# A first sweep taken weight by weight in its first four chunks, with loads held back, stores reordered and PSUM banks dealt by least recent use

## The chip, the cores and the metric

The kernel runs on the 8 NeuronCores of one Trainium2 chip, one batch element of 4096 x 1024 on each core; the cores exchange nothing but share the chip's memory. The metric is device time in microseconds of the slowest core. TensorE is PE in the profile, VectorE DVE, ScalarE ACT, GpSimd POOL, SyncE SP; SP issues most DMAs, on a hardware queue, and POOL issues those that cast float32 to bfloat16, on a software queue.

## The reference, cut to what matters

```python
h = rmsnorm(x, g_pre_mix)                      # (4096, 1024) on a core
q, k, v, g, u, sv, a_ret, a_sgu = split(h @ w_in)
q, k = rotary(q), rotary(k) * 128 ** -0.5      # 4 heads of 128; v: 4 heads of 256
# retention by chunks of 128, a scan forward and one backward, own decays per head
kv[n] = k[n].T @ (v[n] * zeta);  state = decay * state + kv[n]
o = intra(q, k, v) + (q * xi) @ state
y_ret = (layernorm(o) * silu(g)) @ w_ret_o
y_sgu = (gelu(u) * (w_spatial @ layernorm(gelu(sv)) + b)) @ w_sgu_o
x1 = x + rmsnorm((sig(a_ret) * y_ret + sig(a_sgu) * y_sgu) @ w_out, g_post_mix)
y = x1 + rmsnorm(conv_gated_mlp(rmsnorm(x1, g_pre_ffn)), g_post_ffn)   # D_FF 2816
```

## The kernel before

The program of a core has three parts. The first is a **backward sweep** over 32 chunks of 128 positions, last chunk first; r counts them. For chunk r, ACT squares the loaded rows (`square`, L1001) and scales them by the root that POOL makes (`normed`, L1007); PE transposes them (`htrans`, L729), DVE writes them to hT (`ht`, L1222). PE then multiplies by the key weights (`K`), by the two halves of the value weights (`V`), adds kz and v into the backward state (`B`, L736) and multiplies by the two blocks of the spatial unit's weights (`SV`). The helper L715 records all of K, V and SV. DVE rotates the keys (L1295 to L1298), POOL makes kc and kz (L1554 to L1556), ACT copies the values out (L1060), DVE updates the state R (`r_update`, L1270) and ACT copies it (`rbf_copy`, L1019). ACT's gelu of SV (`gating`, L1014), DVE's statistics and `z_write` (L1241) give z. `LAG` is the number of chunks by which SV trails. h, k, v, the state (rb) and z go to scratch in memory for the second part.

The second part is the **mixing**, 8 stages of 512 positions: q, gates, the forward state, the spatial unit and the output projection. The third part is the feed-forward network.

Every engine runs its instructions in the written order, and semaphores join them. Three things set the order around the change:

- **The start.** The key weights `wk_` and the value weights `wv_` come in over POOL's software queue, followed by the first two SV blocks (`to_wbuf`). SP asks at once for the first six row loads (`load_x`, NX = 6 buffers) and for the constants. PE waits for `d_kv[0]` (keys) and then for `d_kv[1]` (both DMAs of the values, split by rows of the weight) inside chunk 0.
- **SP's queue in the sweep.** In iteration r it asks for rows r+6, then stores h (every fourth chunk), k and v of chunk r, then the state of r-2, then z of r-4. z has two buffers: `z_write(m)` waits on DVE until the store of z m-2 has landed.
- **PSUM banks.** A table made while the program is built (`place`) gives each product a bank and the release that its first matmul must wait for. In the sweep all 8 banks go round. In the mixing, fixed groups go round each by themselves: 0 to 3 and 0 to 2 for the gates, (4, 5) or (4, 5, 3) for scores (S), forward state (F), spatial products (SP) and transposes (YT), 6 and 7 for O.

Of the kernel before, what the change touches and what calls it, by code (L numbers as in the profile page):

```python
# [32 lines left out]
CAST_R = [2, 5, 8, 11, 14, 17, 20, 23, 26, 29]  # L33
NSV = 2
LAG = 2
# [14 lines left out]
def build_nc():  # L50
# [46 lines left out]
    with ExitStack() as cm:  # L97
# [23 lines left out]
        d_dc = sem("d_dc")  # L121
# [53 lines left out]
        with ExitStack() as p2:  # L175
# [77 lines left out]
            d_x, d_cs, d_kv, d_wc, d_w = sems("d_x", NX), sems("d_cs", 2), sems("d_kv", 2), sems("d_wc", NW), sems("d_w", NW)  # L253
# [107 lines left out]

            for r in range(2):
                place(('H', r), ALL, v_hT, r + 1)
            for r in range(NCHUNK):
# [3 lines left out]
                for n in range(2):  # L368
                    place(('V', r, n), ALL, a_v, 2 * r + n + 1)
                if r > 0:  # L370
                    for hp in range(2):
                        place(('B', r - 1, hp), ALL, v_R, kv_val(r - 1, hp))
                if r == 2:
                    place(('W',), ALL, s_vset, 4)
                if r == 5:
                    place(('W1',), ALL, s_vset, 5)
                for m in range(r - LAG, r - LAG + 1 if r < NCHUNK - 1 else NCHUNK):
                    for n in range(2):
                        if m >= 0:
                            place(('SV', m, n), ALL, a_gs, 2 * m + n + 1)  # L380
            for j in range(NST + 1):
                for h in range(4):
                    if j < NST:
                        place(('Q', j, h), BIG, v_qm, 4 * j + h + 1)
                        place(('KT', j, h), SMALL, a_kt, 4 * j + h + 1)
                        place(('U', j, h), BIG, a_u, 8 * j + h + 1)
                if j > 0:
                    for c in range(CPS):
                        for n in range(2):
                            place(('WO', j - 1, c, n), BIG if j < NST else (4, 5, 6, 7), v_x1,  # L390
# [3 lines left out]
                for b in range(4, 8):  # L394
                    place(('U', j, b), BIG, a_u, 8 * j + b + 1)
                for t in range(-1, 24):
                    if 0 <= t < 8:
                        place(('G', j, t), GBANKS, v_g, 8 * j + t + 1)
                    elif 8 <= t < 16:
                        place(('AR', j, t - 8), ABANKS, a_tr, 8 * j + t - 8 + 1)  # L400
                    elif t >= 16:
                        place(('AS', j, t - 16), ABANKS, a_ts, 8 * j + t - 16 + 1)
# [1335 lines left out]
```

## Time and profile before

| what | us |
|---|---|
| median of 3 runs | 2257.88 |
| the 3 runs | 2248.96, 2257.88, 2501.31 |
| profiled execution, its own time | 2246.62 |
| its span on the slowest core (core 6) | 2245.1 |
| spans of the 8 cores | 2226.5 to 2245.1 |
| PE busy, share of the span | 2165.7 (96%) |
| DVE / ACT / POOL busy | 1475.2 / 982.5 / 937.9 |

PE is the engine that is nearly always busy, so its idle stretches are what can be won. The page gives the whole span in 40 slices: PE's first slice is 2 tenths busy, the others 9 or more. The DMA line is at 8 or 9 tenths through the sweep and falls to 0 or 1 in the feed-forward part. In the chain of waits, `DMA z_scr<-kT` holds 4% and `DMA T<-w_in` (the key and value weights) 2% of the span.

### The profile page before, as it was taken

How to read it: one execution, taken by the hardware profiler on the slowest of the kernel's cores; microseconds unless marked ns; L12 is line 12 of the kernel's file. 1: busy time of each engine (PE TensorE's matmuls, PEld its weight loads, DVE VectorE, ACT ScalarE, POOL GpSimd, SP SyncE). 2: the span in 40 equal slices, each digit the busy share in tenths (PEclk: the TensorE clock that was granted, in tenths of full speed). 3: DMA queues.
4: the chain of work that ended last, by engine and by line, in shares of the span. 5: the costliest groups of instructions: out<-in, count | busy, mean ns of one | idle time of the engine just before them, and what ended most of it. 6: DMA issues, size and time to landing. Idle time of an engine off the chain costs nothing.

```text
span 2245.1 us, 36567 instructions; the slowest of 8 cores (2226.5 to 2245.1 us)
## 1 busy us (share of the span) xinstructions
PE 2165.7 (96%) x11390; PEld 1080.2 (48%) x11605; DVE 1475.2 (66%) x3137; ACT 982.5 (44%) x1689; POOL 937.9 (42%) x1640
## 2 busy tenths in 40 slices
PE   2999899999999999999999999999999999999998
PEld 1454444545454545454545567444444444444443
DVE  1675667555555646464646478787888888788773
ACT  2695553424241414242424456545455455554442
POOL 2444444343534343434333344444444444444443
PEclk9999999999999999999999999999999999999999
DMA  9989987989999888989656880011111111111102
GB/s 186 229 212 220 229 189 158 216 295 209 282 231 271 218 275 211 275 221 257 228 186 223 279 304 21 37 57 57 57 57 57 57 57 57 57 44 51 33 34 85
DMA packets 113002, 360.50 MB, mean 161 GB/s; under 512 B 9904, under 2 KB 43824, under 8 KB 91952
## 3 DMA queue, kind: packets, MB, share of 16 engines
q1 hardware_dynamic: 78576, 319.83, 44.2%
q0 software_dynamic: 34240, 38.31, 13.1%
q8 instruction: 102, 1.67, 0.3%
q14 instruction: 84, 0.69, 0.1%
HBM read 325.89 MB, written 100.40 MB: 190 GB/s over the span
## 4 chain that ended last, share of the span: by engine, by line
PE 89%; DMA 6%; DVE 2%; issue 1%; POOL 1%; ACT 1%; SPq 0%; DVEq 0%; ACTq 0%; POOLq 0%
PE pb L722 32%; PE pb L772 25%; PE pb L802 13%; PE pb L715 12%; DMA z_scr<-kT 4%; DMA T<-w_in 2%; PE pb L729 1%; PE pb L736 1%; PE pb L915 1%; PE pb L932 1%; PE pb L754 1%; PE pb L918 1%; PE pb L921 1%; DVE acc L1343 0%; PE pb L784 0%
## 5 line engine op out<-in xcount | busy, mean ns | idle before, releaser
L772 PE MATMUL pb<-HB,WUP 128*128 128x512 bf16 (+1 forms) x3117 | 660.6, 355 | 6.4 <-DVE acc L1346 3.6
L722 PE MATMUL pb<-hT,wbuf 128*128 128x512 bf16 x2237 | 521.1, 379 | 3.5
L1670 POOL TENSOR_TENSOR actT<-acc 128x128 bf16<-128x128 f32 x704 | 300.0, 458 | 469.9 <-DVE acc L1359 422.5
L772 PEld LDWEIGHTS pb<-HB,WUP 128*128 128x128 bf16 x3168 | 308.7, 98 | 308.9 <-issue 5.7
L1085 ACT ACTIVATE acc<-pb,cb,cw 128x512 f32<-128x512 f32 x352 | 272.6, 775 | 396.5 <-PE pb L772 391.6
L802 PE MATMUL pb<-WDN,actT 128*128 128x512 bf16 x1334 | 340.5, 379 | 1.6
L722 PEld LDWEIGHTS pb<-hT,wbuf 128*128 128x128 bf16 x2304 | 219.5, 98 | 232.0 <-issue 0.6
L1357 DVE SCALAR_TENSOR_TENSOR acc<-pb,cw,acc 128x510 f32<-128x510 f32 x308 | 230.6, 749 | 1.6
L1353 DVE SCALAR_TENSOR_TENSOR acc<-pb,cw,acc 128x511 f32<-128x511 f32 x308 | 228.0, 740 | 0.0
L802 PEld LDWEIGHTS pb<-WDN,actT 128*128 128x128 bf16 x1364 | 131.7, 97 | 156.3
L1352 DVE SCALAR_TENSOR_TENSOR acc<-edge,cw,acc 128x1 f32<-128x1 f32 x308 | 98.0, 318 | 157.8 <-ACT acc L1085 157.6
L1636 POOL TENSOR_TENSOR sg<-tmp 128x512 bf16<-128x512 f32 x64 | 81.0, 1265 | 216.9 <-DVE tmp L1447 216.9
L1270 DVE SCALAR_TENSOR_TENSOR R<-R,dc,pb 128x256 f32<-128x256 f32 x240 | 100.4, 476 | 46.6 <-PE pb L736 46.5
L1096 ACT ACTIVATE kT<-pb 128x512 bf16<-128x512 bf16 x32 | 19.1, 597 | 239.5 <-PE pb L729 239.5
L722 PE MATMUL pb<-T,wbuf 128*128 128x512 bf16 x504 | 120.6, 379 | 2.8 <-ACT T L1143 2.3
L722 PE MATMUL pb<-yr,wbuf 128*128 128x512 bf16 x499 | 120.2, 379 | 0.7
L1090 ACT ACTIVATE acc<-acc 128x512 f32<-128x512 f32 x176 | 109.3, 621 | 17.5 <-DVE acc L1346 10.3
L715 PE MATMUL pb<-T,yr 128*128 128x512 bf16 x369 | 88.9, 399 | 27.6 <-DMA T<-w_in 21.4
L715 PE MATMUL pb<-wbuf,sg 128*128 128x512 bf16 x499 | 111.1, 379 | 0.7
L1615 POOL TENSOR_SCALAR smr<-mv 128x4 f32<-128x4 f32 x32 | 6.1, 191 | 236.5 <-DVE mv L1417 236.5
L1445 DVE SCALAR_TENSOR_TENSOR tmp<-T,pb 128x512 f32<-128x512 bf16 x64 | 44.0, 688 | 88.9 <-PE pb L722 88.5
L715 PE MATMUL pb<-T,hT 128*128 128x512 bf16 x368 | 84.3, 384 | 5.2 <-DVE tmp L1298 4.4
(162 smaller groups left out, 2923.8 us busy)
## 6 DMA issues: line engine op xcount, KB each, us to landing
wbuf<-wblk SPq DMA_DIRECT2D x117, 1024.0 KB, 8.8
xb<-x_scr SPq DMA_DIRECT2D x62, 512.0 KB, 4.1
out<-xb SPq DMA_DIRECT2D x31, 512.0 KB, 2.6
sg<-x SPq DMA_DIRECT2D x22, 512.0 KB, 12.8
wup_b<-w_up POOLq DMA_DIRECT2D x11, 1024.0 KB, 22.8
WUP<-wup_b SPq DMA_DIRECT2D x11, 1024.0 KB, 15.3
xr<-x SPq DMA_DIRECT2D x16, 512.0 KB, 7.5
yr<-x SPq DMA_DIRECT2D x16, 512.0 KB, 11.9
```

The source lines that it names most:

```text
L715: ins = e.matmul(bank(*key), lhsT=lhs[:, kb, c * 128:(c + 1) * 128], rhs=w[:, kb, :], start=(kb == 0), stop=(kb == 7))
L722: ins = e.matmul(bank(*key), lhsT=w[:, kb, (b % 4) * 128:(b % 4) * 128 + 128], rhs=rhs[:, kb, :], start=(kb == 0), stop=(kb == 7))
L772: ins = e.matmul(up_pair(K)[:, t * 512:t * 512 + 258] if j == 0 else up_bank(K), lhsT=WUP[ch // 4][:, kb, (ch % 4) * 128:(ch % 4) * 128 + ...
L802: ins = e.matmul(banks[4 + 2 * (P % 2) + n], lhsT=actT[:, q, :], rhs=WDN[:, jj, n * 512:(n + 1) * 512], start=(jj == 0), stop=(jj == NJ - 1))
L1085: act(out=acc[2 * (p % 2) + half][:], in_=u, func=AF.Identity, bias=cb[:, ch:ch + 1], scale=cw[:, ch, tap:tap + 1])._wait_ge(f_up, K + 1). ...
L1090: act(out=a[:], in_=a[:], func=AF.Gelu_apprx_tanh)._wait_ge(f_cv, 4 * p + 2).then_inc(f_ga, 1)
L1270: stt(out=R32[:, h, :], in0=R32[:, h, :], scalar=dc[:, d0 + h:d0 + h + 1], in1=src, op0=ALU.mult, op1=ALU.add).then_inc(v_R, 1)
L1352: stt(out=a[:, 0:1], in0=was[:, ch, 1:2], scalar=cw[:, ch, 1:2], in1=a[:, 0:1], op0=ALU.mult, op1=ALU.add)
L1353: stt(out=a[:, 1:512], in0=u[:, 0:511], scalar=cw[:, ch, 1:2], in1=a[:, 1:512], op0=ALU.mult, op1=ALU.add).then_inc(f_cv, 1)
L1357: stt(out=a[:, 2:512], in0=u[:, 0:510], scalar=cw[:, ch, 0:1], in1=a[:, 2:512], op0=ALU.mult, op1=ALU.add)._wait_ge(f_cv, 2 * K + 1)
L1636: tt(out=mT[:, b, :], in0=tmp[2 * (b % 2)][:], in1=tmp[2 * (b % 2) + 1][:], op=ALU.add)._wait_ge(v_m2, n + 1).then_inc(g_m, 1)
L1670: ins = tt(out=actT[:, slot[j, i, c4][0], :], in0=acc[2 * (p % 2)][:, c4 // 2, r], in1=acc[2 * (p % 2) + 1][:, c4 // 2, r], op=ALU.mult)
```

## The change

It has four parts.

1. **Chunks 0 to 3 weight by weight.** PE does K of four chunks, then the first value half of four chunks, then the second; the value weights are now split by columns, with a semaphore for each half. ACT, DVE and POOL are written to match. `LAG` is 5 instead of 2, and the casts of later weights move by two chunks.
2. **Loads held back.** SP waits for the key weights before it asks for rows 2 to 4, for the first value half before rows 5 and 6, for the second before row 7; the constants are asked for later still.
3. **Order of stores.** In iteration r the state of r-2 and z of r-7 go out ahead of h, k and v.
4. **Banks.** `place` takes the bank that was dealt longest ago; in the mixing all but O's share banks 0 to 5 or all 8.

```diff
-CAST_R = [2, 5, 8, 11, 14, 17, 20, 23, 26, 29]
+CAST_R = [4, 7, 10, 13, 16, 19, 22, 25, 28, 30]
-LAG = 2
+LAG = 5
@@ the table of banks
-            ALL, BIG, SMALL = tuple(range(8)), (0, 1, 2, 3, 6, 7), (4, 5)
-            GBANKS, ABANKS, SMALL3 = (0, 1, 2, 3), (0, 1, 2), (4, 5, 3)
+            ALL, LOW, HIGH, ENDS = tuple(range(8)), (0, 1, 2, 3, 4, 5), (6, 7), (0, 1, 2, 3, 6, 7)
             def place(key, of, done, value):
-                n = turn.get(of, 0)
-                turn[of] = n + 1
-                b = of[n % len(of)]
+                b = min(of, key=lambda b: (turn.get(b, -1), b))
+                turn[b] = len(plan)
                 plan[key] = (b, last[b])
                 last[b] = (done, value)
...
-                        place(('G', j, t), GBANKS, v_g, 8 * j + t + 1)
+                        place(('G', j, t), LOW, v_g, 8 * j + t + 1)
...
-                        place(('S', i), few, v_PT, i + 1)
+                        place(('S', i), LOW, v_PT, i + 1)
...
-                place(('SO', j, b), BIG, v_m1, 8 * j + b + 1)
+                place(('SO', j, b), SRB, v_m1, 8 * j + b + 1)
@@ SP
-                for q in range(2, NX):
-                    load_x(q)
-                e.dma_start(out=dcs, in_=dconst[:, :, :]).then_inc(d_dc, 16)
+                e.wait_ge(d_kv[0], 16)
+                load_x(2)
+                load_x(3)
+                load_x(4)
+                e.wait_ge(d_kv[1], 16)
+                load_x(5)
+                load_x(6)
+                e.wait_ge(d_kv[2], 16)
+                load_x(7)
                 load_cs(1)
...
+                    if r >= 2:
+                        store_rb(r - 2)
+                    if r >= LAG + 2:
+                        store_z(r - LAG - 2)
                     if r % CPS == 2 and s > 0:
                         ... h
                     if s > 0:
                         ... k, v
-                    if r >= 2:
-                        store_rb(r - 2)
-                    if r >= LAG + 2:
-                        store_z(r - LAG - 2)
@@ PE
+                e.wait_ge(d_kv[0], 16)
+                for r in range(4):
+                    key_mm(r)
+                    if r < 2:
+                        htrans(r + 2)
+                e.wait_ge(d_kv[1], 16)
+                for r in range(4):
+                    value_mm(r, 0)
+                htrans(4)
+                e.wait_ge(d_kv[2], 16)
+                for r in range(4):
+                    value_mm(r, 1)
+                    if r > 0:
+                        back_mm(r - 1)
+                htrans(5)
+                for r in range(4, NCHUNK):
...
@@ ACT
+                for r in range(4):
+                    value(r, 1)
+                    if r >= 2:
+                        rbf_copy(r - 2, rst[r - 2])
+                square(6)
+                normed(6)
+                rbf_copy(2, rst[2])
+                square(7)
@@ POOL
-                    e.dma_start(out=wv_[:, 4 * n:4 * n + 4, :], in_=w_in[n * 512:(n + 1) * 512, 1024:2048].rearrange(
-                        "(kb p) c -> p kb c", p=128)).then_inc(d_kv[1], 16)
+                    e.dma_start(out=wv_[:, :, n * 512:(n + 1) * 512], in_=w_in[:, 1024 + n * 512:1536 + n * 512].rearrange(
+                        "(kb p) c -> p kb c", p=128)).then_inc(d_kv[1 + n], 16)
```

The first place is PE's queue from the start of the program. L729 is the transpose of a chunk's rows (8 matmuls a chunk), L715 keys and values (8 a product), L736 the backward state. Before:

```order
L729 MATMUL pb<-identb,on 128x128 x24
L715 MATMUL pb<-T,yr 128x512 x24
L729 MATMUL pb<-identb,on 128x128 x8
L715 MATMUL pb<-T,yr 128x512 x24
L736 MATMUL pb<-v,kz 128x256 x4
```

And now (the helpers stand at L758, L744 and L765):

```order
L758 MATMUL pb<-identb,on 128x128 x16
L744 MATMUL pb<-T,yr 128x512 x8
L758 MATMUL pb<-identb,on 128x128 x8
L744 MATMUL pb<-T,yr 128x512 x8
L758 MATMUL pb<-identb,on 128x128 x8
L744 MATMUL pb<-T,yr 128x512 x48
L758 MATMUL pb<-identb,on 128x128 x8
L744 MATMUL pb<-T,yr 128x512 x16
L765 MATMUL pb<-v,kz 128x256 x4
```

The six products after the third L758 are two of keys and four of the first value half; chunk 2's transpose now stands between the keys of chunks 0 and 1.

The second place is ACT's queue where the second value half is copied out. L1099 copies values, L1067 the state, L1049 and L1055 are square and normed of the next rows:

```order
L1099 ACTIVATE v<-pb 128x512 [waits p_v] x3
L1067 ACTIVATE Rbf<-R 128x512 [waits v_R] x2
L1099 ACTIVATE v<-pb 128x512 [waits p_v]
L1067 ACTIVATE Rbf<-R 128x512 [waits v_R] x2
L1049 ACTIVATE junk,ss<-sg 128x1024 [waits a_sq,d_x0]
L1055 ACTIVATE on<-sg,ss 128x1024 [waits p_ht,g_rs]
L1067 ACTIVATE rbc<-R 128x512 [waits v_R] x2
L1049 ACTIVATE junk,ss<-sg 128x1024 [waits a_sq,d_x1]
```

The rows of chunk 6 (L1049, L1055) now come behind two copies of the state.

The third place is SP's queue in one iteration of the sweep with an h store. Before:

```order
L464 DMA sg<-x 128x1024 [waits a_xn]
L505 DMA h_scr<-hT 128x4096 [waits v_hT]
L508 DMA k_scr<-kc 128x512 [waits g_rot]
L510 DMA v_scr<-v 128x1024 [waits a_v]
L473 DMA rb_scr<-Rbf 128x1024 [waits a_rb]
L479 DMA z_scr<-kT 128x1024 [waits v_z]
```

And now:

```order
L481 DMA uT<-x 128x1024 [waits a_xn]
L490 DMA rb_scr<-Rbf 128x1024 [waits a_rb]
L496 DMA z_scr<-kT 128x1024 [waits v_z]
L536 DMA h_scr<-yr 128x4096 [waits v_hT]
L539 DMA k_scr<-kc 128x512 [waits g_rot]
L541 DMA v_scr<-v 128x1024 [waits a_v]
```

State and z no longer stand behind the waits for the rotated keys and the copied values of the same iteration.

## Rows read from the trace of the kernel before

**Rows 1.** PE's timeline: start us, us, operation, idle before; start, one chunk, sweep's end

```profile
24.01 3.57 PE L715 MATMUL pb<-T,yr 128*128 128x512 bf16 x8 [1.67 <-DMA T<-w_in]
47.33 6.38 PE L715 MATMUL pb<-T,yr 128*128 128x512 bf16 x16 [19.75 <-DMA T<-w_in]
...
155.50 0.61 PE L729 MATMUL pb<-identb,on 128*128 128x128 bf16 x8
...
161.57 3.62 PE L715 MATMUL pb<-wbuf,yr 128*128 128x512 bf16 x16
165.02 0.61 PE L729 MATMUL pb<-identb,on 128*128 128x128 bf16 x8
...
364.72 1.89 PE L722 MATMUL pb<-hT,wbuf 128*128 128x512 bf16 x8
```

**Rows 2.** The weights' tile T over 0 to 120 us: issues, and issue to landing

```profile
L1512 POOL DMA_DIRECT2D T<-w_in x2: 747/752/757, 3.3 to 4.0; - x2
L1510 POOL DMA_DIRECT2D T<-w_in x1: 922/922/922, 2.4 to 2.4; - x1
...
DMA to landing us min/median/max: 21.5/35.0/43.2
```

**Rows 3.** SP's queue (packets, MB, engine share) in 0:12, 12:24, 24:36, 36:47.3 us

```profile
q1 hardware_dynamic: 788, 1.22, 36.2%
...
q1 hardware_dynamic: 729, 2.45, 59.3%
...
q1 hardware_dynamic: 453, 1.14, 39.4%
...
q1 hardware_dynamic: 756, 0.85, 30.9%
```

**Rows 4.** Timelines of ACT, POOL and DVE at the start: the steps between rows and transpose

```profile
5.30 1.06 ACT L1001 ACTIVATE junk<-sg 128x1024 bf16<-128x1024 f32 x1 [2.96 <-DMA sg<-x]
...
13.06 1.13 ACT L1007 ACTIVATE on<-sg,ss 128x1024 bf16<-128x1024 f32 x1
...
13.52 0.55 POOL L1537 TENSOR_TENSOR ss<-ss,mhalf 128x1 f32<-128x1 f32 x1
...
60.45 1.29 ACT L1019 ACTIVATE Rbf<-R 128x512 bf16<-128x512 f32 x2 [0.48 <-DVE R L1268]
...
65.73 1.66 DVE L1270 SCALAR_TENSOR_TENSOR R<-R,dc,pb 128x256 f32<-128x256 f32 x4 [1.17 <-PE pb L736]
```

**Rows 5.** Waits of PE, then of DVE, 66 to 366 us: total us, times, longest

```profile
PE pb L715 <- DVE tmp L1298: 9.8, 4, 4.4
...
DVE kT L1241 <- DMA z_scr<-kT: 44.4, 11, 7.8
```

**Rows 6.** The chain that ended last, 150 to 300 us, and DVE's z_write behind it

```profile
155.67 0.45 PE pb L729 x8
...
161.29 0.45 PE pb L736 x4
...
164.64 16.09 DMA z_scr<-kT
...
185.91 16.13 DMA z_scr<-kT
...
229.00 19.68 DMA z_scr<-kT
...
180.82 0.81 DVE L1241 TENSOR_SCALAR kT<-gsv,mv,sms 128x1024 bf16<-128x1024 f32 x1 [4.41 <-DMA z_scr<-kT]
```

**Rows 7.** A window: its length, busy of five engines, PE clock, DMA share, GB/s

```profile
200.00:250.00 50.00, 43.23 (x228) 21.28 (x229) 26.13 (x55) 21.44 (x36) 16.54 (x29) 0.97 1.09 229
```

**Rows 8.** Waits of PE in the mixing, 366 to 1304 us

```profile
PE pb L722 <- ACT T L1143: 2.3, 3, 0.8
PE pb L736 <- DVE PT L1401: 0.6, 1, 0.6
PE pb L932 <- DVE tmp L1423: 0.4, 2, 0.2
```

**Rows 9.** PE's timeline in the mixing, stage 0: scores, then forward state

```profile
396.95 0.39 PE L891 MATMUL pb<-qT,kT 128*128 128x128 bf16 x4
397.33 0.38 PE L736 MATMUL pb<-v,kz 128*128 128x256 bf16 x2
```

More of the change, by code:

```diff
@@ L519, in sync_prog @@
                 store_rb(KV0 - 1)
+                for m in range(NCHUNK - LAG - 2, NCHUNK):
+                    store_z(m)
                 asked = [NW - NSV]
@@ L1020, in rbf_copy @@
                             func=AF.Identity)._wait_ge(v_R, kv_val(m, hp)).then_inc(a_rb, 1)
-                for q in range(4):
-                    square(q)
-                    if q > 0:
-                        normed(q - 1)
+                square(0)
                 e.wait_ge(d_const, 16 * 3)
@@ L1033, in scalar_prog @@
                 ins.then_inc(s_aset, 1)
+                normed(0)
+                for q in range(1, 4):
+                    square(q)
+                    normed(q)
                 def decay(h):
@@ L1043, in decay, with value @@
                             s_z, 2 * h + 2).then_inc(s_aset, 1)
-                for r in range(NCHUNK):
-                    i = NCHUNK - 1 - r
-                    c = i % CPS
+                def value(r, n):
+                    c = (NCHUNK - 1 - r) % CPS
+                    if r >= CPS and n == 0:
+                        e.wait_ge(p_kv, 2 * (r - 3))
+                        e.wait_ge(d_vst[c], 16 * (r // CPS))
+                    act(out=v8[:, c, n * 512:(n + 1) * 512], in_=bank('V', r, n),
+                        func=AF.Identity)._wait_ge(p_v, v_val(r, n)).then_inc(a_v, 1)
+                square(4)
+                normed(4)
+                for r in range(4):
+                    value(r, 0)
+                square(5)
+                normed(5)
+                for r in range(4):
+                    value(r, 1)
[5 more added lines that the diff above has]
+                square(7)
+                for r in range(4, NCHUNK):
                     if 6 <= r < 14:
                         if r == 6:
-                            e.wait_ge(d_dc, 16)
+                            e.wait_ge(d_const, 16 * 4)
                         decay(r - 6)
@@ L1298, in vector_prog @@
                     tt(out=q4[3], in0=b4[:, :, 1, :], in1=cosb, op=ALU.mult).then_inc(v_rm, 1)
-                    if r == 3:
+                e.wait_ge(d_const, 16 * 3)
+                e.wait_ge(s_aset, 1)
+                e.tensor_scalar_add(out=lg[:], in0=lg[:], scalar1=1.0).then_inc(s_vset, 1)
+                e.tensor_scalar_mul(out=lg[:], in0=lg[:], scalar1=-1.0)._wait_ge(s_aset, 2).then_inc(s_vset, 1)
+                ht(0)
+                ht(1)
+                for r in range(4):
+                    key_rot(r)
+                    if r < 3:
+                        ht(r + 2)
+                e.wait_ge(s_aset, 3)
+                for m in range(3):
+                    r_update(m, 'B', m, 4)
+                ht(5)
+                for r in range(4, NCHUNK):
+                    if r + 2 < NCHUNK:
+                        ht(r + 2)
+                    if r >= LAG + 2:
+                        z_write(r - LAG - 2)
+                    key_rot(r)
+                    if r == 8:
                         e.tensor_copy(out=wspT[:].rearrange("p g q -> p (g q)"), in_=bankt('W')[:, 0:512])._wait_ge(
                             s_pset, 1).then_inc(s_vset, 1)
-                    if r == 6:
+                    if r == 10:
                         e.wait_ge(s_pset, 2)
@@ L1558, in gpsimd_prog @@
                            g_rot, 2 * r + 2).then_inc(g_kz, 1)
+                for r in range(4):
+                    key_sum(r)
+                    if r % 2 == 1:
+                        rstd(4 + r // 2)
+                rstd(6)
+                rstd(7)
+                for r in range(4, NCHUNK):
+                    if r + 4 < NCHUNK:
+                        rstd(r + 4)
+                    key_sum(r)
                     if r in CAST_R:
```

169 lines of the change are left out of this document (84 added, 85 removed).

## The prediction

> **What bounds the kernel now.** PE is busy for 96% of the span, so I read first where it is not. Its timeline [rows 1] shows the largest hole at the start: chunk 0's keys at 24.01, then 19.75 us of waiting for the value weights, until 47.33. From there a chunk takes 165.02 - 155.50 = 9.52 us, 32 of them 304.6, and the mixing begins at 364.72. Before 47.33 three transposes (0.45 us each at full speed [rows 6]) and one product of keys (8 matmuls, half of the 3.45 us from 161.57 to 165.02: 1.73) had been done, 3.1 us of work. The first 16 matmuls after the hole took 6.38 instead of 3.45, 2.9 more. So the sweep stands where one would that began at 47.3 + 2.9 - 3.1 = 47.1 and never stopped, plus 364.7 - 47.1 - 304.6 = 13.0 us of stalls.
>
> The waits say where those are [rows 5]: PE waited 9.8 us for DVE's rotation (banks that DVE had not released), and DVE 44.4 us for z stores to land. The chain of waits [rows 6] shows the loop: a store of z takes 16.1 to 19.7 us, and the next of the same parity starts 21.27 us later (185.91 - 164.64) where two chunks need 19.04. The window [rows 7] shows PE at 43.2 of 50 us there and a DMA share of 1.09. In the mixing PE waits little: 3.3 us by name [rows 8], and short pauses too small to be listed [rows 9]. The feed-forward part is not touched.
>
> **The change part by part**, on core 6, the slowest, whose profiled time is 2246.6.
>
> *When the weights land.* The keys land at 2.4 + 21.5 = 23.9, the later value half at 4.0 + 43.2 = 47.2 [rows 2]. Until 24 us SP's queue moved 1.22 + 2.45 = 3.67 MB beside them [rows 3]; now only rows 0 and 1 and one table, 1.3 MB. The 2.4 MB taken away used 12 x 0.593 = 7.1 us of engine time per 2.45 MB, so the keys should land near 17.5 (I take 6.4 us of the 7.0). Until 47.3 the queue moved 5.66 MB; now seven row loads and the table, 3.9 MB. The 1.8 MB less, at the later rate (1.99 MB in 12 x 0.394 + 11.3 x 0.309 = 8.2 us), is 7.2 us: the second value half at 40.
>
> *What PE does until then.* Rows 2 are asked for at 17.5. The program's first load was being squared at 5.30 [rows 4], some 4 us after the first issue, so rows 2 are there at about 22.2. Square 1.15, root 0.85 (to 14.07 in rows 4, begun behind the square), scaling 1.13 and the hand-overs make chunk 2's transpose start at 25.6. Behind it stand the keys of chunk 1, another transpose, the keys of 2 and 3, four products of the first value half and a transpose: 7 x 1.73 + 3 x 0.45 = 13.5, with the slow first matmuls 2.9 more, so PE reaches the second value half at 42.0. That is behind the landing (40), so the rows, not the weights, set it. By then 5 transposes and 8 products are done, 16.0 us, so the sweep stands as if begun at 26.0: **21.1 us** gained. The ends: 36 us if the rows come in 3 us and PE is fast at once (27 gained), 50 if SP's queue gets the 95 GB/s of 24 to 36 us (1.14 MB in 12) beside the casts, 5.5 us a load and a hole at each transpose (13 gained).
>
> *What the new order costs.* Call PE's start on the second half t. It would come to chunk 6's transpose at t + 4 x 1.73 + 3 x 0.44 (the state's matmuls [rows 6]) + 0.45 = t + 8.7, say 8.5. But ACT now squares rows 6 behind the copies of state 0 and 1. B of chunk 0 is done at t + 3.9; the copy of state 0 stands behind the third value copy and ends at t + 7.6 (1.29 us, rows 4); DVE's update of state 1 (1.66, rows 4) waits for it, its copy ends at t + 10.2; square, root and scaling add 3.2. The transpose starts at t + 13.5: **5.0 us lost**, which the trace of before cannot show; the ends are 2 (copies done half by half) and 8. It has a good side: the first SV block is needed at t + 25.7, and the casts of both have the 28 us from the second value half's landing on, where the two value DMAs had landed 8.9 us apart (38.3 and 47.2 [rows 2]).
>
> *The sweep.* z of a chunk now has to land before z two chunks later is written, but the store no longer waits for this chunk's keys and values. The loop is landing, z_write 0.81 [rows 6], issue 0.5, handovers 0.2: latency plus 1.5. With the 16.1 us of the chain it is 17.6, below 19.04; with 19.7 it is 21.2. Moved ahead of h, k and v (up to 1.4 MB at 0.2 MB a us, the 229 GB/s of rows 7), z should land in less. I take 3 us of stalls left of 13: **10 us** gained, from none to 13. LAG 5 moves three chunks' SV to the end of the sweep; PE has the same work, and what follows (the last gelu, the statistics, z) hangs on the last SV as before. The later casts move by 2 chunks, 19 us; no wait of PE in rows 8 is for them, so nothing.
>
> *The banks.* The forward state of chunk 1 of a stage starts 0.38 behind the scores [rows 9], whose four matmuls need 0.22 (half of a transpose's 0.45 [rows 6]): 0.16 in each of 8 stages, and about as much at its second half: 2.6. With the 3.3 of rows 8 and some 0.15 of hand-over for each of their six waits, that is **7 us**. Under the new table I set each release against the moment at which PE needs the bank in this trace: the nearest is 1.8 us early, so all of it goes. Between 0 and 7.6; below nothing only if engines drift by more than 1.8 us.
>
> *Sum.* 21.1 - 5.0 + 10 + 7 = 33.1: 2246.6 - 33 = 2213.5. The profiled execution stands 2.3 and 11.3 us under the two undisturbed runs shown, and 11.3 under their median, so I forecast **2217** for a median of runs.
>
> **Two rules of the Trainium skill.** PE idles between the keys of chunk 0 and of chunk 1, and rows 1 show what the matmuls behind a hole take: 3.57 us for 8, against 1.73 later. The Trainium skill (TensorE: Matmul & The Clock Gate, the HAM clock gate) says that the array falls to 1.2 GHz when idle and returns to 2.4 GHz after sustained work. By that rule every hole at a transpose is paid a second time; with one warm-up the sum stands as above, with a slow clock through all keys and the first value half it is the cold rival below.
>
> SP's loads and POOL's casts run side by side in rows 2 and 3, each slowed. The Trainium skill (DMA: Bandwidth & Descriptors, Queues, rings and completion order) says that each DMA engine takes turns between its queues a packet at a time. By that, holding back loads helps the casts as long as SP's queue is empty and not once rows 2 to 4 are asked for; the trace agrees in that SP's share fell only from 59% to 39% as its queue ran dry.
>
> **The rivals.**
>
> - *Cold matmuls.* PE stays slow through keys 1 to 3 and the first value half: 7 x 1.73 = 12.1 more instead of 2.9, so 9 us: 2226. For it: the single product at 24.01 was slow throughout. Against: at 47.33 the slow part ended within 16 matmuls.
> - *Rows late.* t is 50 instead of 42, as priced above: 2225. For it: SP's queue had only 95 GB/s beside the casts. Against: 204 GB/s from 12 to 24.
> - *DMA is simply full.* The stalls of 13 us were for bandwidth, not for an order: the share is above 1 over 50 us [rows 7], the same bytes now go in less time, and latency grows until the loop binds again: 2227. Against: from 155.50 to 165.02 PE ran its full pace beside a z store of 16.1 us.
> - *Slower than before.* The z loop again, with SP's queue longer: z of r-7 now follows a row load and the state store that waits for ACT, and DVE's rotation waits behind it. A pair of chunks takes latency + 1.5; above 17.5 us of latency it costs something, above 20.3 for 12 pairs (12 x 2.8 = 33) all of the gain. At 23 us, 66 instead of 3: 2280. For it: 19.7 has been seen. Against: the store stands further forward.
> - *The copies of state do not hold rows 6 up* and the stalls vanish: 2205 to 2208.
>
> **How the numbers follow.** Forecast (2207 to 2223) 0.44; DMA full 0.17, rows late 0.12, cold 0.10; better than forecast 0.11; slower 0.06. The range takes the good case and joins of two of the middle ones: 2201 to 2241. 2% of 2258 is 45 us, about what a measurement of this kernel can tell from no change; faster by more than that is under 2213, the lower third of the forecast and the better case: 0.28. Slower by 2% (2303) needs a latency of 25 us: 0.03. Within 2%: 0.69.
>
> **What would show it.** Keys landing at 16 to 20 us, the second value half at 38 to 43; PE's products of it starting at 40 to 45; a wait of PE at L758 for `on` (ACT) of 3 to 7 us near 52; z stores of 16 us or less off the chain, DVE's wait for them near nothing; no waits of PE in the mixing such as those of rows 8; and the sweep ending near 339 on the slowest core, with the spans of the cores closer together. It is wrong if the second half lands after 47, if z is still in the chain, or if PE gains new waits in the mixing.

## The result: 0.5% faster, about a third of the forecast

The changed kernel takes **2238.97 us** (median), the kernel before 2254.11 beside it; the ratio is **0.9947 [0.9932, 0.9963]**, a gain of 12 us where 33 were forecast, and the time lies near the upper end of the range (2201 to 2241). The ratios leave out the runs in which some cores had a clearly lower clock, all above 2300 us here; the medians of the others are 2249.80 before and 2238.74 after. The profiled execution of after took 2241.0 us, that of before 2246.6, so these two stand only 5.6 us apart: before's is 3.2 under that median, after's 2.3 above its own. What follows on places is read from these two, what a part is worth in the end from the ratios.

The page of the changed kernel, core 3, the slowest: busy times, the DMA share in 40 slices, the chain by line.

```profile
PE 2179.6 (97%) x11605; PEld 1083.4 (48%) x11605; DVE 1473.2 (66%) x3137; ACT 984.2 (44%) x1689; POOL 936.7 (42%) x1640
...
DMA  9999977999999997989656880011111111111102
...
PE pb L751 30%; PE pb L801 26%; PE pb L744 15%; PE pb L831 13%; DMA z_scr<-kT 2%; DMA wbuf<-wblk 2%; PE pb L758 1%; PE pb L765 1%; DMA T<-w_in 1%; PE pb L980 1%; PE pb L783 1%; PE pb L963 1%; PE pb L969 1%; PE pb L966 1%
```

The z store is still in the chain, and a new entry stands beside it, the reload of weight blocks in the mixing (`wbuf<-wblk`).

**The start.** PE's timeline of after, core 3 (start, us, operation, idle before), against [rows 1]:

```profile
17.70 3.57 PE L744 MATMUL pb<-T,yr 128*128 128x512 bf16 x8 [1.35 <-DVE yr L1286]
28.83 1.01 PE L758 MATMUL pb<-identb,on 128*128 128x128 bf16 x8 [7.56 <-ACT on L1055]
...
35.85 8.79 PE L744 MATMUL pb<-T,yr 128*128 128x512 bf16 x40 [0.56 <-DVE yr L1286]
...
44.93 3.62 PE L744 MATMUL pb<-T,yr 128*128 128x512 bf16 x16
53.10 0.82 PE L765 MATMUL pb<-v,kz 128*128 128x256 bf16 x4 [4.55 <-ACT v L1099]
53.71 3.39 PE L744 MATMUL pb<-T,yr 128*128 128x512 bf16 x8
...
57.38 1.89 PE L744 MATMUL pb<-T,yr 128*128 128x512 bf16 x8
...
64.64 1.01 PE L758 MATMUL pb<-identb,on 128*128 128x128 bf16 x8 [4.49 <-ACT on L1055]
65.45 7.79 PE L744 MATMUL pb<-T,hT 128*128 128x512 bf16 x24
...
73.96 5.34 PE L744 MATMUL pb<-T,hT 128*128 128x512 bf16 x24
```

The keys landed at 17.1 to 17.9 us over the eight cores, the last value half at 37.9 to 39.1, both as forecast. PE began the second half at 44.93 instead of 42.0. Then come two holes: the forecast one at 64.64 (4.49), and one of **4.55 us at 53.10 that the prediction did not have**. Behind each the matmuls are slow: 24 of them take 7.79 us at 65.45 and 5.34 at 73.96.

**The sweep.** Waits of PE and DVE from 66 to 366 us (total, times, longest), then the chain from 186 to 300, then a window, all core 3; they answer to [rows 5], [rows 6] and [rows 7]:

```profile
DVE kT L1305 <- DMA z_scr<-kT: 27.8, 5, 8.4
...
PE pb L744 <- DVE tmp L1351: 7.0, 2, 5.0
```

```profile
191.47 23.54 DMA z_scr<-kT
222.92 28.35 DMA z_scr<-kT
```

```profile
200.00:250.00 50.00, 46.66 (x255) 23.19 (x253) 25.19 (x53) 24.17 (x41) 17.29 (x31) 1.00 1.06 227
```

The store of z takes 23.5 and 28.4 us on the chain instead of 16 to 20, and DVE and PE still wait behind it. It is so on every core: the longest of a core's 28 z stores took 16.9 to 21.3 us from issue to landing before, and 26.6 to 28.8 us now.

**The mixing.** All waits of PE in it, core 3, 366 to 1304 us:

```profile
PE pb L751 <- DMA wbuf<-wblk: 6.6, 3, 2.6
```

The three kinds of [rows 8] are gone, and a kind that was not there has come: 1.2 to 6.6 us of it on each of the eight cores.

**One account for all kernels.** By the forecast's unit prices, 52.8 us of the sweep's 304.6 are done at the end of chunk 6's keys in before, and 42.5 in after (three SV blocks of 3.45 fewer, LAG 5). That gives two numbers for each core: the time at which a sweep that never stopped would have had to begin to be that far (*begun*), and the *stalls* from there until its last SV. A third, *rest over*, is what the rest takes over the shortest length of its parts seen on any core (stage 0 from the sweep's end 101.7, stages 1 and 2 115.9 each, 3 to 7 581.1, after them 956.6). Before has 47.7, 12.6 and 9.0 on its slowest core, the first two as the prediction had them (47.1 and 13.0). Means over the cores of one profiled execution each, the slowest span, and the ratio of times to before:

```
kernel                     begun  stalls  rest over  slowest  ratio to before
before                      44.6     6.3     9.4     2245.1
after                       42.6     8.5     5.1     2239.4   0.9947 [0.9932, 0.9963]
e1  roots                   36.3     5.8     0.7     2223.7   0.991  [0.989, 0.993]
e2  roots, square           34.1    10.1     1.3     2226.5   0.9915 [0.9898, 0.9932]
e3  few stores              42.3     0.6     3.6     2227.5   0.9919 [0.9901, 0.9936]
e4  e2 and e3               33.8     7.0     3.1     2224.9   none
e5  before, new banks       44.9     6.0     1.7     2235.0   0.9949 [0.9936, 0.9963]
e6  4 z buffers             42.2     2.3     1.9     2227.0   0.9914 [0.99, 0.9927]
e7  e2, constants later     34.7     6.7     0.3     2222.8   0.9903 [0.9885, 0.9922]
e8  e7, 4 z, casts later    35.0     0.3     1.3     2214.4   0.986  [0.9845, 0.9875]
e9  before, banks, 4 z      46.7     3.2     2.5     2239.8   0.9953 [0.9937, 0.9969]
e10 old store order         42.2    10.7     5.2     2242.9   0.9945 [0.9926, 0.9963]
e11 rows asked at once      40.8     8.4     4.8     2238.0   0.995  [0.9933, 0.9967]
e12 before, z first         47.5     6.8     9.9     2249.1   0.9986 [0.9976, 0.9996]
e13 casts a stage later     42.0     5.7     0.4     2227.3   0.9922 [0.9905, 0.9938]
e14 roots, 4 z              36.2     3.6     0.6     2220.7   0.9917 [0.9887, 0.9948]
e15 e7, 4 z                 33.3     2.2     1.2     2217.8   0.9884 [0.9867, 0.9901]
```

### The profile page after: what moved, and what is told of

It reads as the page before. It is cut to its first block, busy times and chain, and to the rows that moved or that the text cites. A ratio compares the mean times of both kernels' runs of the same rounds, so it can differ in the third digit from the quotient of the medians.

```text
span 2239.4 us, 36798 instructions; the slowest of 8 cores (2226.0 to 2239.4 us)
## 1 busy us (share of the span) xinstructions
PE 2179.6 (97%) x11605; PEld 1083.4 (48%) x11605; DVE 1473.2 (66%) x3137; ACT 984.2 (44%) x1689; POOL 936.7 (42%) x1640
## 4 chain that ended last, share of the span: by engine, by line
PE 89%; DMA 5%; DVE 2%; issue 1%; another core or an unknown queue 1%; ACT 1%; POOL 1%; SPq 0%; DVEq 0%; ACTq 0%; POOLq 0%
PE pb L751 30%; PE pb L801 26%; PE pb L744 15%; PE pb L831 13%; DMA z_scr<-kT 2%; DMA wbuf<-wblk 2%; PE pb L758 1%; PE pb L765 1%; DMA T<-w_in 1%; PE pb L980 1%; PE pb L783 1%; PE pb L963 1%; PE pb L969 1%; PE pb L966 1%
## 5 line engine op out<-in xcount | busy, mean ns | idle before, releaser
L751 PE MATMUL pb<-hT,wbuf 128*128 128x512 bf16 x2304 | 531.2, 380 | 2.4 <-DMA wbuf<-wblk 2.4
L1154 ACT ACTIVATE acc<-acc 128x512 f32<-128x512 f32 x176 | 109.3, 621 | 16.9 <-DVE acc L1417 9.2
L744 PE MATMUL pb<-wbuf,sg 128*128 128x512 bf16 x512 | 112.1, 379 | 0.0
L744 PE MATMUL pb<-T,hT 128*128 128x512 bf16 x384 | 90.1, 394 | 7.0 <-DVE tmp L1351 7.0
L744 PE MATMUL pb<-T,yr 128*128 128x512 bf16 x384 | 90.8, 394 | 1.9 <-DVE yr L1286 1.9
## 6 DMA issues: line engine op xcount, KB each, us to landing
wbuf<-wblk SPq DMA_DIRECT2D x117, 1024.0 KB, 10.6
```

The costliest lines, as they stand in the source:

```text
L744: ins = e.matmul(bank(*key), lhsT=lhs[:, kb, c * 128:(c + 1) * 128], rhs=w[:, kb, :], start=(kb == 0), stop=(kb == 7))
L751: ins = e.matmul(bank(*key), lhsT=w[:, kb, (b % 4) * 128:(b % 4) * 128 + 128], rhs=rhs[:, kb, :], start=(kb == 0), stop=(kb == 7))
L1154: act(out=a[:], in_=a[:], func=AF.Gelu_apprx_tanh)._wait_ge(f_cv, 4 * p + 2).then_inc(f_ga, 1)
```

## The experiments

### e1: the missed hole (one root moved)

The chain of waits of after, core 3, 44 to 60 us (start, us, what), leads into the hole at 53.10:

```profile
47.35 0.34 DVE tmp L1351
...
47.76 0.72 POOL kc L1622
48.48 0.68 POOL kc L1623
...
49.24 1.04 POOL kz L1624
...
50.63 0.56 POOL ss L1608
...
51.22 1.15 ACT on L1055
52.37 0.49 ACT v L1099
```

POOL's program has the root of chunk 5 behind the rotated keys of chunk 3, whose rotation waits for PE; ACT's scaling of chunk 5 waits for that root and stands ahead of the first copy of the second value half, which PE waits for.

```diff
+                    if r == 3:
+                        rstd(5)
                     key_sum(r)
-                    if r % 2 == 1:
-                        rstd(4 + r // 2)
+                    if r == 1:
+                        rstd(4)
```

> The changed kernel with one edit: POOL makes the root of rows 5 before it sums chunk 3's keys, not after. Theory A (start): PE's 4.6 us wait at the first state product is ACT waiting for that root, so it falls to under 1 us and the time falls by 3 to 4 us against the changed kernel (2239 to about 2235). Theory B (DMA full): the wait goes, but PE then loses as much more in the z loop between 180 and 300 us, and the time stays within 1 us of 2239.

Measured: 2227.09 us, ratio 0.991: 8 us better than after, where theory A had 3 to 4. PE's timeline, core 3:

```profile
45.10 3.62 PE L744 MATMUL pb<-T,yr 128*128 128x512 bf16 x16
49.32 0.60 PE L765 MATMUL pb<-v,kz 128*128 128x256 bf16 x4 [0.60 <-ACT v L1099]
...
59.18 0.61 PE L758 MATMUL pb<-identb,on 128*128 128x128 bf16 x8 [4.49 <-ACT on L1055]
59.62 7.03 PE L744 MATMUL pb<-T,hT 128*128 128x512 bf16 x24
```

The hole falls from 4.55 to 0.60, the matmuls behind it run at full pace, and the start gains 6.3 us (42.6 to 36.3): the hole and its slow matmuls. The cause of this hole is shown. By the table, stalls and rest are also 2.7 and 4.4 smaller than in after; this edit does not touch them directly, and why they fell is not shown.

### e2: chunk 6's square between the copies of state

```diff
-                    if r >= 2:
-                        rbf_copy(r - 2, rst[r - 2])
+                    if r == 2:
+                        rbf_copy(0, rst[0])
                 square(6)
+                rbf_copy(1, rst[1])
                 normed(6)
```

> As e1, and ACT squares and scales rows 6 between the copies of state 0 and 1 instead of behind both. Theory A: PE's wait at chunk 6's transpose (4.5 us) falls to about 2 or less too, together 6 to 8 us against the changed kernel (about 2232). Theory B: the sweep ends no earlier than 353 to 357 us on the slower cores, and the time stays near 2239.

Measured: 2227.97 us, so no better than e1: moving the square as well brought nothing in the time. The start gains 2.2 more, but stalls rise from 5.8 to 10.1. The chain from 60 to 170 us on core 2, and ACT's wait there:

```profile
60.95 25.20 DMA uT<-x
```

```profile
ACT junk L1049 <- DMA uT<-x: 5.8, 1, 5.8
```

A row load was in flight for 25 us. It was asked for behind three loads of constants (1 MB).

### e3 and e4: fewer bytes in the sweep

e3 leaves out most of the stores of h, keys and values: those of the first four chunks alone are stored, and all stages load these, so its output is not the reference's. e4 is the same with e2's edits. The core of it:

```diff
-                    if r % CPS == 2 and s > 0:
+                    if r == 2:
...
-                    if s > 0:
+                    if u == 0:
```

> The changed kernel with 18 MB less to move: h, k and v are stored for the first four chunks only and every stage loads those (its output is not the reference's). Theory B: the z stores land in under 10 us throughout, DVE's wait for them and PE's 4 to 10 us behind it vanish, the sweep ends near 345 us on every core, and the time falls by 8 to 12 us. Rival (order of the z loop alone): z still takes 15 us or more around 200 us and the stalls stay.

> e2's order of the start together with e3's lighter traffic (output not the reference's). If B is right, the start's gain that e2 gives back is kept here: 6 to 8 us below e3, in all some 16 to 20 us below the changed kernel. If A alone is right, e2 and e4 gain the same against e1-less and light kernels, and e3 alone gains nothing.

Measured: 2229.17 us for e3, 6 us better than after by the ratios (8 to 12 expected), with stalls of 0.6 where after has 8.5; no z store is in flight for more than 12 us. e3 also lifts the waits for the stores that it leaves out, but none of these stands in the list of waits of after's core 3. e4 has no ratio; its profile, 14.5 us under after's on the slowest core (16 to 20 expected), has stalls of 7.0, all between chunks 6 and 15, at the same late row load as e2 (in flight for 27.8 us on core 0). So fewer bytes take away the stalls at the z stores, not those at the early row load. And that does not yet say whether bytes bind or the time that a store is in flight, which the bytes lengthen.

### e5: the banks alone, on the kernel before

```diff
-            ALL, BIG, SMALL = tuple(range(8)), (0, 1, 2, 3, 6, 7), (4, 5)
+            ALL, LOW, HIGH, ENDS = tuple(range(8)), (0, 1, 2, 3, 4, 5), (6, 7), (0, 1, 2, 3, 6, 7)
...
-                b = of[n % len(of)]
+                b = min(of, key=lambda b: (turn.get(b, -1), b))
+                turn[b] = len(plan)
...
```

> The kernel before, with only the new dealing of PSUM banks (least recent use) in the mixing part; the start, the sweep and the order of the stores are as before. The prediction put the banks at 7 us, from the waits of [rows 8], which is a ratio of 0.9969. Theory A (the waits of [rows 8] fell on the path, and their end is all the banks bring): 6 to 8 us faster, stages 1 and 2 near 116 us as in the changed kernel, no wait of TensorE in mixing on a result that frees a bank. Theory B (the waits were followed by others, for the weights' blocks that a stage waits for, and the bank waits only took their place): under 3 us.

Measured: 0.9949, as much as the whole change. The stages and what follows fall from 9.4 to 1.7 us over their shortest, 7.7 by the profile; the ratio says 8 to 14. Stages 3 to 7 go from 586.1 to 581.1 on every core. The waits of [rows 8] are gone; on three cores waits for reloads (`wbuf<-wblk`) of 1.7 to 2.2 us have come, with before's cast times. So **the whole measured gain of the change can be had from the banks alone**, and start and sweep, 26 us of the forecast, brought nothing net.

### e6: four z buffers

```diff
-zst = [kT[:, 2 * k:2 * k + 2].rearrange("p c h n -> p (c h n)") for k in range(2)]
+zst = [kT[:, 2 * k:2 * k + 2].rearrange("p c h n -> p (c h n)") for k in range(2)] + [
+    r[:, 0:512].bitcast(BF16) for r in xr]
...
-                    elif m >= 2:
-                        e.wait_ge(d_zst[m % 2], 16 * (m // 2))
+                    elif m >= 4:
+                        e.wait_ge(d_zst[m % 4], 16 * (m // 4))
```

> The changed kernel with four staging buffers for the z rows in place of two, so that a store of 28 us no longer holds the row two behind. Theory A (the sweep's stalls come from the store's latency, as the chain after has it, 23.5 and 28.4 us): the stalls between chunks 15 and 31 go, the sweep ends some 5 to 8 us earlier on the slow cores, 2231 us. Theory B (the DMA engines have more bytes to move than the sweep has time): the stalls move to another wait (a row load, the stores of key and value) and the time stays within 3 us of the changed kernel.

Measured: 0.9914; stalls 2.3 for 8.5. The z stores of its slowest core (180 to 240 us) take 19.0 and 27.3 us in the median, no less than in after, and DVE's wait for them is gone from its list. PE's longest wait in the sweep there, 66 to 366 us, and the window that answers to [rows 7]:

```profile
PE pb L747 <- ACT v L1102: 3.3, 2, 2.0
```

```profile
200.00:250.00 50.00, 48.46 (x261) 24.15 (x265) 30.84 (x64) 25.25 (x43) 18.52 (x33) 1.00 1.08 233
```

Same bytes, no shorter latency, more bandwidth (233 for 227 GB/s), and PE busy 48.5 of 50 us. So for most of the stalls, 6.2 of 8.5 us, the DMA engines were not the limit: two buffers against a latency above 20 us were. By the table another 3 us of the gain lie behind the sweep, where waits for reloads were shorter in this execution. The Trainium skill (Trainium Kernel Development and Optimization, Best Practices) advises to double-buffer so that DMA and compute overlap; here, where a store is in flight for more than two chunks (19.04 us), two buffers did not cover it and four did, all but 2.3 us of stalls.

### e7 and e8: the constants behind the row load, and all repairs together

```diff
-                    if r == 4:
-                        e.dma_start(out=gposth[:], ...
-                        ...
                     if r >= 2 and r + NX < NCHUNK:
                         load_x(r + NX)
+                    if r == 6:
+                        e.dma_start(out=gposth[:], ...
+                        ...
```

e8 adds to e7 the four z buffers, and:

```diff
-                    if r % 4 == 3 and 2 <= u <= NW - NSV + 1:
-                        b = NSV + u - 2
+                    if r % 4 == 3 and 5 <= u:
+                        b = NSV + u - 5
...
-q = 3 * (j - 1) + n
+q = 3 * (j - 2) + n
```

> The kernel of e2 with the three loads of constants (the gain row, the two tables of the spatial filter, 1 MB) requested at chunk 6 behind the row load, not at chunk 4 ahead of it; what is computed from them is two chunks later. Theory A (between chunks 6 and 15 e2 lost 5 us because the row load of chunk 10 stood behind these and landed after 28.8 us): K6 to K15 in 86 to 87 us, the sweep's end near 344 and 2223 us. Theory B (bytes, not order): the same 5 us are lost at another row, 2228 us.

> The kernel of e7 with three more edits: the casted weights' blocks are stored 12 chunks later (the last three stages of the sweep), the casts of the later weights' blocks begin one stage later, and the z rows have four staging buffers. If bytes in the sweep are what bounds it and the start is repaired, the sweep ends at 341 to 343 us on every core and the mixing stages take 116 us: 2214 to 2219 us. If the moved stores only collide later, the mixing stages or the last third of the sweep give back 4 us or more: 2222 us or above.

Measured: e7 2226.59 us (0.9903), e8 **2218.38 us** (0.986). In e7 the order of the constants removes a part only: stalls 6.7 for 10.1, and its slowest core still lost 13.7 us in the sweep; theory A's 2223 was not reached. e8 came as expected (2214 to 2219 if the bytes bind). Its stalls are 0.3 on every core, and the window on its slowest core reads

```profile
200.00:250.00 50.00, 50.00 (x279) 25.10 (x278) 33.26 (x67) 30.09 (x48) 21.90 (x39) 1.00 1.11 227
```

PE is busy without a gap at the highest DMA share of all these windows. A share above 1 had spoken for "DMA is simply full" in the prediction; here it stands beside no stall at all. How much of e8's gain is the buffers and how much the moved casts and stores, e15 asks. e8 is 31 us below before and beats both kernels.

### e9: before with the banks and the z buffers

Before with the edits of e5 and e6 together; it says what the new start and orders are worth once both sides have the rest.

> The kernel before with the new dealing of banks (e5) and four z buffers in place of two (as e6); the start, LAG, the casts and the order of the stores are as before. It says what the new start and the new order bring once both have the same banks and buffers: e6 stands at a ratio of 0.991. Theory A (before's slowest core also lost its sweep time to the z loop, and the new start brings only some 5 us on the slowest core because new waits between 45 and 66 us take 10 of the forecast 16): its stalls go too, the sweep ends near 354 us on the slowest core (as begun at 49.4, plus 304.6) and the ratio is 0.990 to 0.993, level with e6 within 4 us. Theory B (the new start and order are worth the 16 us forecast, and something else hid it): it is at least 8 us behind e6, 0.995 or above.

Measured: 0.9953, not level with e6 (0.9914) as theory A had it, but 9 us behind, as theory B had it. With two z buffers (after against e5) the start and the orders bring nothing, with four they bring 9 us. On before's side the buffers did nothing to the time (0.9953 and 0.9949): stalls fell from 6.0 to 3.2, while that execution's start was 1.8 later. PE's list of waits in its mixing, core 3, 366 to 1304 us, is one line:

```profile
PE pb L726 <- DMA wbuf<-wblk: 5.4, 2, 3.4
```

So the waits for reloads come here too, in a kernel that has the start, `LAG` and cast times of before.

### e10 and e12: the place of the z store in the queue

```diff
-                    if r >= 2:
-                        store_rb(r - 2)
-                    if r >= LAG + 2:
-                        store_z(r - LAG - 2)
                     if r % CPS == 2 and s > 0:
...
+                    if r >= 2:
+                        store_rb(r - 2)
+                    if r >= LAG + 2:
+                        store_z(r - LAG - 2)
                     if r % 4 == 3 and 2 <= u <= NW - NSV + 1:
```

That is e10, on the changed kernel; e12 is the reverse move, on the kernel before.

> The changed kernel with the stores of state and z behind those of h, k and v in SP's queue, as before the change. Theory A (the store of z is late because of the bytes beside it, its place in the queue is worth little): within 4 us of the changed kernel, ratio 0.993 to 0.997. Theory B (the prediction: z first shortens the loop by the time that SP waits for this chunk's keys and values): the sweep ends 8 us or more later than in the changed kernel, ratio 0.998 or more.

> The kernel before with the stores of state and z ahead of those of h, k and v, nothing else. If the place in the queue is worth something (the prediction: part of the 10 us of the sweep), the stalls between chunks 6 and 31 shrink from 4.5 us on average and 10.9 on the slowest core by 3 us or more, ratio 0.997 or below; if not, 0.999 to 1.002.

Measured: 0.9945 for e10, the changed kernel's own ratio, and 0.9986 [0.9976, 0.9996] for e12, 1 to 5 us, with no fewer stalls (6.8 and 6.3). The order of the stores is worth nothing in the changed kernel that these runs can tell, and a few us at most on the kernel before.

It does change how long a z store is in flight, and not in the direction that the prediction had. The 28 z stores of core 3 from issue to landing, the changed kernel (z first) and then e10 (z last):

```profile
DMA to landing us min/median/max: 2.0/10.9/28.3
```

```profile
DMA to landing us min/median/max: 2.0/8.6/21.4
```

The longest of each core's stores took 26.6 to 28.8 us with z first and 20.2 to 25.5 with z last; on the kernel before 22.1 to 28.9 (e12, z first) and 16.9 to 21.3 (z last). Issued earlier, the store is in flight for longer, and the time of the kernel hardly moves.

### e11: the row loads not held back

```diff
-                e.wait_ge(d_kv[0], 16)
-                load_x(2)
-                ...
-                load_x(7)
+                for q in range(2, 8):
+                    load_x(q)
```

> The changed kernel with the row loads 2 to 7 requested at once, not behind the landing of the weights. By the prediction's terms the keys land at 23 to 24 us and the last value half near 45 to 47, so TensorE reaches chunk 6's transpose 2 to 4 us later than in the changed kernel (64 to 66 us start of it becomes 67 to 70), and the time is 2 to 4 us longer, ratio 0.996. If holding the loads back is what the start rests on, it is 8 us or more.

Measured: 0.995, so not the 2 to 4 us longer that were expected. The landings of the weights' tile on core 3 (from issue), the changed kernel first, e11 second:

```profile
DMA to landing us min/median/max: 15.1/22.5/33.7
```

```profile
DMA to landing us min/median/max: 23.8/32.6/39.4
```

Holding the rows back does bring the keys 8.7 us forward and the last half 5.7; the sum had 6.4 and 7.2. It buys nothing: e11's PE begins the second value half at 43.15 us on core 0 and 44.74 on core 3, where the changed kernel's core 3 has 44.93, since with the rows already there it has no 7.56 us hole at 28.83. In the mean over the cores e11's sweep even stands as begun 1.8 us earlier (40.8 against 42.6). Weights or rows, the later of the two sets it. What moves the start from before's 44.6 is the order "weight by weight" with the values split by columns, which e11 keeps; holding the rows back is not. The Trainium skill (DMA: Bandwidth & Descriptors, Queues, rings and completion order), which has the DMA engines take turns between queues, agrees with the landings; the landings were not what bound.

### e13: the casts of the feed-forward weights a stage later

```diff
-q = 3 * (j - 1) + n
+q = 3 * (j - 2) + n
```

> The changed kernel with the casts of the feed-forward weights one stage later each (none in stages 1, 5 a time as before from stage 2 on). Theory A (TensorE's waits of 6.6, 3.0 and 1.2 us on the slower cores for weight blocks in stages 1 and 2 come from the 1.3 to 1.5 MB casts beside the reloads): stage 1 is 115.9 us on every core, what was lost there moves to later stages or vanishes, up to 4 us faster, ratio 0.993. Theory B (they come from what the sweep leaves unfinished, late casts of blocks or stores): stages 1 and 2 still show 117 to 121 us on several cores, ratio 0.9947.

Measured: 0.9922, 5.6 us better than after (up to 4 expected). Stages 1 and 2 take 115.9 us on every core, but for a wait of 0.4 us on the slowest. PE's waits from 366 to 1304 us on its slowest core:

```profile
PE pb L801 <- DVE acc L1417: 2.1, 1, 2.1
PE pb L751 <- DMA wbuf<-wblk: 0.4, 1, 0.4
```

The waits for reloads go when the casts beside them go. But e7 and e14 keep the casts and have next to none of these waits either (0.2 us at most), and e1 has them on two cores only (2.2 and 0.2 us), while e3, whose sweep ends about as early as theirs, has up to 5.2. What decides between them was not found.

### e14 and e15: which repairs suffice

e14 is the changed kernel with e1's and e6's edits, e15 is e7 with four z buffers, both without moved casts or stores of blocks.

> The changed kernel with POOL's root of chunk 5 ahead of the sum of keys of chunk 3 (e1) and four z buffers (e6), the same bytes moved as in the changed kernel. Chunk 6's keys at 78.8 us (e1), no stalls after (264.4 us to the end of the sweep in e6): sweep's end 343, 2217 to 2221 us, ratio 0.986 to 0.988. If the earlier start only brings the sweep sooner to loads that are late (as in e2), the sweep ends at 346 to 350 and the ratio is 0.989 to 0.991.

> The kernel of e7 with four z buffers: e8 without its later stores of weight blocks and later casts. If e8's gain over e7 (8 us) came from the z buffers, the time is within 2 us of e8 (ratio 0.986); if from the bytes moved out of the sweep, it is near e7 (0.990).

Measured: e14 2224.55 us, e15 2222.85. The times behind e14's ratio scatter from 2221 to 2246, so its interval is wide. Its start and stalls (36.2, 3.6) fit neither of the two cases expected: the sweep ends at 344.4 us in the mean. e15 is 0.24% above e8: the z buffers brought 4 us over e7 and the moved casts and stores about 5 more, each theory in half; the intervals of e7 and e15, and of e15 and e8, overlap, so neither size is sharp.

## Why the prediction was wrong, point by point

On the slowest cores (core 6 before, core 3 after) the start gained 47.7 - 42.9 = 4.8 us, the sweep 12.6 - 10.1 = 2.5, and the rest lost 10.6 - 9.0 = 1.6: 5.7 us, the difference of the spans. Forecast were 16.1, 10 and 7. Two signs that the prediction had named for being wrong came: z is still in the chain, and PE has new waits in the mixing.

- **Landings: right.** Keys at 17.1 to 17.9 (17.5), second half at 37.9 to 39.1 (40). That they no longer bind was also said (rows, not weights), but not drawn to its end: e11 shows that the holding back is then worth nothing.
- **PE at the second half: 2.9 us late.** Rows 2 landed at 25.4 to 26.0 instead of 22.2 (on core 3 they were in flight for 7.9 us; the prediction took the time of the program's first load, 4.7), and the transpose came at 28.83 instead of 25.6. "As if begun" at that point was 44.9 - 16.0 = 28.9, 18.2 us gained instead of 21.1.
- **What the new order costs: the step with the largest miss.** Between 44.93 and the end of chunk 6's keys 14.0 us were lost, not 5.0. The prediction followed one chain, ACT's copies of state to chunk 6's transpose, and had its size right (4.49 us). It did not follow POOL's written order, in which chunk 5's root stands behind keys that wait for PE; that was 4.55 us more. And it charged slow matmuls once (2.9 us), ahead of the second half: each of the two holes was followed by them, 7.63 us from 65.45 to 73.08 for 24 matmuls that take 5.18 later, 3.23 instead of 1.73 behind the first. The granted clock of the stretch from 45 to 66 us was 0.86, in e1, without the first hole, 0.92. Behind the first hole, behind the second, and after both, core 3 (a window's length, busy of five engines, PE clock, DMA share, GB/s):

```profile
54.00:56.00 2.00, 2.00 (x6) 0.76 (x5) 1.02 (x4) 0.00 (x0) 0.00 (x0) 0.50 1.04 277
65.00:69.00 4.00, 4.00 (x16) 1.79 (x14) 1.23 (x1) 3.06 (x5) 0.74 (x2) 0.50 1.04 247
73.00:75.00 2.00, 2.00 (x19) 1.33 (x17) 1.43 (x4) 1.12 (x2) 1.05 (x2) 1.00 1.09 217
```

  A clock of 0.50 is the lower of its two levels, 1.2 of 2.4 GHz. The Trainium skill's rule (TensorE: Matmul & The Clock Gate, the HAM clock gate) that the array falls to its lower clock when idle, which the prediction weighed against this change, agrees with both holes. At the start the clock's rows do not show it: 1.00 stands over 17.0 to 21.3 us on core 3, where 8 matmuls took 3.57 us all the same. The "cold" rival placed that cost before 42 us and was right in kind, not in place.
- **The sweep's 10 us: the second step that failed.** The loop was right: landing, write, issue, two chunks; e6 shows it. Its size was not. The prediction took a latency of 16 to 20 us and had it shrink by going first in the queue. It grew, to 23.5 and 28.4 on the chain, and e10 and e12 show that going first made the longest stores longer (20.2 to 25.5 us became 26.6 to 28.8) and gained next to nothing in the time. The prediction's slower rival had its threshold (above 17.5) and condition (23 us seen) met, yet it priced 12 pairs at 2.8 us and more; here the long stores were single ones, five waits of DVE, 27.8 us, against 11 and 44.4 before. "DMA is simply full" came near (2227 forecast, 2238.97 measured), but e6 and e8 exclude its reason for most of the stalls.
- **The banks: right, and undersized.** 7 forecast, 7.7 by the stage lengths of e5, 8 to 14 by its ratio. The waits of [rows 8] and the short pauses of [rows 9] went as said: the forward state starts 0.22 us behind the scores in e5 and in the changed kernel, 0.38 before.
- **Nothing new in the mixing: the third step that failed.** The prediction let nothing rise where the bank waits went. Waits for reloads beside casts, 6.6 us on the slowest core, appeared in the changed kernel, and the rest lost 1.6 us where 7 were forecast; e13 takes these waits away. The moved cast times of the sweep, for which the prediction put nothing, are not needed for them: e5 and e9 have before's cast times and waits of up to 2.2 and 5.4 us. A wait of 2.3 us stands on one core of e12 too, without the new banks. What brings them out stays open.
- **The starting value: right.** The profiled execution of before stands 3.2 us under the median of the runs compared; the prediction had added 3.5.

With the missed steps repaired and the same new start, e8 gives 31 us, about 5 of them from moved casts and stores that the prediction did not have: a gain of the size that was forecast exists, but not in this version.

## What to carry to other kernels

Before a store or load is moved, compare its time in flight under load with the number of buffers times the step: where it is longer, another buffer was worth more here than another place in the queue, and a DMA share above 1 is no proof that bytes bind. On the kernel before, the same buffers brought nothing, so it has to be measured where the stalls are. When the order of work is rewritten, follow every engine's written order to the instruction that PE waits for, not only the one that looks long, and charge the slow matmuls behind every hole. And hold a transfer back only where the one that it makes room for is the last to arrive.

## What was not expected of the hardware

- 256 KB stores were in flight for 19 to 28 us at 227 to 233 GB/s, in kernels with many stalls and with few alike; time in flight is not a sign of harm by itself.
- In e1 the sweep ended on cores 0, 2, 4 and 6 at 349.4 to 352.5 us, on 1, 3, 5 and 7 at 341.3 to 342.1, with the same start; the odd ones had 0.6 to 1.2 us of stalls, the even ones 9 to 12.5. No such split stands in e2 or e6, a weaker one in e7 and e10, and its cause is open.
- After the two holes of the changed kernel's start, 24 matmuls took 7.79 us, with one hole 7.03 (e1), at full pace 5.34.
